# Query weights loaded ahead of the final norm, and the final norm written to other buffers than the residual tile

## The edit

The four loads of query weights move out of `phase_B` into `load_wq`. It is called ahead of `phase_A(0)` for the first group, and between `phase_D(g)` and `phase_E(g)` for the others. `phase_E` no longer writes `xg`: the residual sum and the final norm go to four scratch buffers of `phase_A` (`u_sb` and `v_sb` for the first tile, `tmpA` and `tmpB` for the second), which now lie side by side in one allocation of the same total size, and the outputs are stored from there. The two tiles use separate columns of `st`.

```diff
--- before.py
+++ after.py
@@ -219,10 +219,11 @@
     tb16 = sb("tb16", [P, D], BF16)
     hT = sb("hT", [P, 8, 128], BF16)
     p_sb = sb("p_sb", [P, 2, 512])
-    u_sb = sb("u_sb", [P, 512])
-    v_sb = sb("v_sb", [P, 512])
-    tmpA = sb("tmpA", [P, 512])
-    tmpB = sb("tmpB", [P, 512])
+    atmp = sb("atmp", [P, 4, 512])
+    u_sb = atmp[:, 0, :]
+    v_sb = atmp[:, 1, :]
+    tmpA = atmp[:, 2, :]
+    tmpB = atmp[:, 3, :]
     dTb = sb("dTb", [P, 512], BF16)
     vnb = sb("vnb", [P, 512], BF16)
     st = sb("st", [P, 64])
@@ -548,9 +549,6 @@
         h2T = h2T2[:, par]
         H2K = [("h2T", par, 0), ("h2T", par, 1)]
         ALLG = [("G", b) for b in range(64)]
-        for qq in range(4):
-            A("sp", lambda e, qq=qq: e.dma_start(out=wqb[:, qq], in_=wqs_d[qq]), reads=["wqs"],
-              writes=[("G", b) for b in range(qq * 8, qq * 8 + 8)], dma_key=("wqb", qq))
         A("dve", lambda e: e.memset(bar[:, 0:1], 0.0), reads=BTMPK, writes=BTMPK + BKEYS)
         AB1 = [("arB1", s) for s in range(4)]
         AB2 = [("arB2", s) for s in range(4)]
@@ -827,22 +825,28 @@
         for j in range(2):
             ti = g * 2 + j
             XJ = ("xg", par, j)
-            xj = xg[:, j, :]
+            x3 = atmp[:, 2 * j:2 * j + 2, :].rearrange("p a n -> p (a n)")
+            XK = ["u_sb", "v_sb"] if j == 0 else ["tmpA", "tmpB"]
+            c0 = 48 + 4 * j
             for n in range(2):
-                A("dve", lambda e, n=n, j=j: e.tensor_tensor(out=xg[:, j, n * 512:(n + 1) * 512],
-                                                             in0=ps[j * 2 + n][:],
-                                                             in1=xg[:, j, n * 512:(n + 1) * 512], op=ALU.add),
-                  writes=[XJ], excl=[PB(j * 2 + n)])
-            A("act", lambda e, xj=xj: e.activation(out=tb16[:], in_=xj, func=AF.Square, accum_out=st[:, 48:49]),
-              reads=[XJ], writes=["tb16", ("st", 48)])
-            rstd_from(48, 1.0 / D, (49, 50, 51))
-            A("dve", lambda e, xj=xj: e.scalar_tensor_tensor(out=xj, in0=xj, scalar=st[:, 51:52], in1=nfin[:],
-                                                             op0=ALU.mult, op1=ALU.mult),
-              reads=[("st", 51), "nfin"], writes=[XJ])
-            A("sp", lambda e, xj=xj, ti=ti: e.dma_start(out=out_d[ti * 128:(ti + 1) * 128, :], in_=xj),
-              reads=[XJ], dma_key=("ost", j))
-
-
+                A("dve", lambda e, n=n, j=j, x3=x3: e.tensor_tensor(out=x3[:, n * 512:(n + 1) * 512],
+                                                                    in0=ps[j * 2 + n][:],
+                                                                    in1=xg[:, j, n * 512:(n + 1) * 512], op=ALU.add),
+                  reads=[XJ], writes=[XK[n]], excl=[PB(j * 2 + n)])
+            A("act", lambda e, x3=x3, c0=c0: e.activation(out=tb16[:], in_=x3, func=AF.Square,
+                                                          accum_out=st[:, c0:c0 + 1]),
+              reads=XK, writes=["tb16", ("st", c0)])
+            rstd_from(c0, 1.0 / D, (c0 + 1, c0 + 2, c0 + 3))
+            A("dve", lambda e, x3=x3, c0=c0: e.scalar_tensor_tensor(out=x3, in0=x3, scalar=st[:, c0 + 3:c0 + 4],
+                                                                    in1=nfin[:], op0=ALU.mult, op1=ALU.mult),
+              reads=[("st", c0 + 3), "nfin"], writes=XK)
+            A("sp", lambda e, x3=x3, ti=ti: e.dma_start(out=out_d[ti * 128:(ti + 1) * 128, :], in_=x3),
+              reads=XK, dma_key=("ost", j))
+
+    def load_wq():
+        for qq in range(4):
+            A("sp", lambda e, qq=qq: e.dma_start(out=wqb[:, qq], in_=wqs_d[qq]), reads=["wqs"],
+              writes=[("G", b) for b in range(qq * 8, qq * 8 + 8)], dma_key=("wqb", qq))
 
     def merge(l1, l2):
         n1, n2 = len(l1), len(l2)
@@ -872,10 +876,13 @@
             for a_, kw_ in lm:
                 pg.add(*a_, **kw_)
 
+    load_wq()
     phase_A(0)
     merged([lambda: phase_B(0), lambda: phase_C(0)], (lambda: phase_A(1)) if NGRP > 1 else None)
     for g in range(NGRP):
         phase_D(g)
+        if g + 1 < NGRP:
+            load_wq()
         phase_E(g)
         if g + 1 < NGRP:
             merged([lambda g=g: phase_B(g + 1), lambda g=g: phase_C(g + 1)],
```

## What the kernel has to compute

```python
def _peer(h, w_q, keys, u_tab, v_tab):              # T = B*S tokens, blocks of 128
    def block(xc):
        q = (xc @ w_q).reshape(PEER_TOKEN_BLOCK, PEER_HEADS, 2, PEER_D_HALF)
        s = jnp.einsum('chpd,pkd->chpk', q, keys)
        s1, i1 = lax.top_k(s[:, :, 0], PEER_TOPK)
        s2, i2 = lax.top_k(s[:, :, 1], PEER_TOPK)
        ...
        cv, ci = lax.top_k(cand, PEER_TOPK)
        ...
        gate = jax.nn.softmax(cv.astype(jnp.float32), axis=-1).astype(xc.dtype)
        ...
        act = jax.nn.gelu(jnp.einsum('cd,ckd->ck', xc, u_sel), approximate=False)
        return jnp.einsum('ck,ckd->cd', gate * act, v_sel)
    ...

def reference(x, norm_mix, w_in, ...):
    for l in range(DEPTH):
        h = _rmsnorm(x, norm_mix[l])
        z = h @ w_in[l]
        ...
        x = x + mixed @ w_out[l]
        h2 = _rmsnorm(x, norm_ffn[l])
        x = x + _peer(h2, peer_wq[l], peer_keys[l], peer_u[l], peer_v[l])
    return _rmsnorm(x, norm_final)
```

## Baseline

| what | value |
|---|---|
| time, median of 3 runs | 9044.66 us (9024.26 to 9305.65) |
| the profiled execution | 8991.81 us, span 8990.2 us |
| PE busy | 5530.9 us, 62% of the span |
| DVE busy | 4843.3 us, 54% |
| ACT busy | 2971.8 us, 33% |
| chain that ended last, by engine | PE 33%, DVE 26%, DMA 24%, ACT 10% |
| query weight loads (L552) | 64 of 1024 KB, median 9.7 us to landing |
| x loads (L421) | 32 of 512 KB, median 12.8 us to landing |

### One profiled run, no edit

How to read it: one execution, slowest core, us unless ns; L and a number is a source line. 1 busy time by engine, 2 the same in 40 slices (tenths; PEclk the granted TensorE clock), 3 DMA queues, 4 the chain that set the end, 5 groups by cost and what they waited for, 6 DMA issues and landing times.

```text
span 8990.2 us, 116198 instructions; the slowest of 8 cores (8949.9 to 8990.2 us)
## 1 busy us (share of the span) xinstructions
PE 5530.9 (62%) x35672; PEld 3614.3 (40%) x35672; DVE 4843.3 (54%) x11932; ACT 2971.8 (33%) x4990; POOL 0.4 (0%) x5
## 2 busy tenths in 40 slices
PE   1334483847658393856748384765839385674838
PEld 1333252524435262534525252443526253452525
DVE  2223738365563837465473836556383746547383
ACT  0223424224252523325242422425242332524242
POOL 0000000000000000000000000000000000000000
PEclk8556696978869596877869697887959687786959
DMA  8994180725427081634618072543708163451818
GB/s 252 325 326 138 54 260 24 236 92 157 163 87 241 11 280 47 199 121 130 198 53 271 14 241 87 164 156 95 234 17 282 39 208 113 137 189 59 265 40 265
DMA packets 691424, 1409.43 MB, mean 157 GB/s; under 512 B 76672, under 2 KB 80896, under 8 KB 681600
## 3 DMA queue, kind: packets, MB, share of 16 engines
q1 hardware_dynamic: 690816, 1402.00, 48.4%
HBM read 1313.62 MB, written 88.08 MB: 156 GB/s over the span
## 4 chain that ended last, share of the span: by engine, by line
PE 33%; DVE 26%; DMA 24%; ACT 10%; issue 5%; SPq 2%; DVEq 0%; ACTq 0%
DMA s_arB<-uts 15%; PE ps L791 13%; PE ps L815 12%; ACT s_rep L706 4%; DMA s_G<-peer_u 4%; DVE s_OH L720 3%; DMA s_xg<-x 2%; PE ps L744 2%; DMA s_G<-peer_v 2%; PE ps L564 2%; DVE s_arB L672 2%; DVE s_G L675 2%; DVE s_arB L668 2%; DVE s_OH L733 2%; PE ps L431 1%
## 5 line engine op out<-in xcount | busy, mean ns | idle before, releaser
L810 DVE TENSOR_TENSOR s_ga<-s_gl,s_G 128x256 bf16<-128x256 f32 x2048 | 1228.8, 600 | 2639.5 <-PE ps L815 2572.8
L791 PE MATMUL ps<-s_h2T,s_arB 128*128 128x256 bf16 x16384 | 2140.0, 274 | 186.7 <-DMA s_arB<-uts 178.9
L815 PE MATMUL ps<-s_arB,s_ga 128*128 128x512 bf16 x8192 | 2104.4, 379 | 24.3 <-DVE s_ga L810 24.3
L791 PEld LDWEIGHTS ps<-s_h2T,s_arB 128*128 128x128 bf16 x16384 | 1570.9, 98 | 930.1 <-ACT s_gl L807 307.1
L807 ACT ACTIVATE s_gl<-ps 128x256 f32<-128x256 f32 x2048 | 785.5, 384 | 3012.8 <-PE ps L791 3012.6
L744 PE MATMUL ps<-s_OH 128*128 128x128 bf16 x4096 | 636.3, 284 | 908.0 <-DVE s_OH L729 430.8
L815 PEld LDWEIGHTS ps<-s_arB,s_ga 128*128 128x128 bf16 x8192 | 797.9, 98 | 571.8 <-issue 43.5
L744 PEld LDWEIGHTS ps<-s_OH 128*128 128x128 bf16 x4096 | 379.1, 123 | 1210.2 <-ACT s_G L750 531.1
L706 ACT CAST s_rep<-s_abg 128x1536 bf16<-128x1536 f32 x512 | 753.5, 1475 | 0.0
L750 ACT CAST s_G<-ps 128x512 bf16<-128x512 f32 x1024 | 598.5, 588 | 344.6 <-PE ps L744 338.3
L720 DVE TENSOR_TENSOR s_OH<-s_iota_rep,s_abg 128x1024 bf16<-128x1024 bf16 x512 | 623.0, 1217 | 11.3 <-PE ps L744 9.4
(11 more groups left out here) (112 smaller groups left out, 4815.4 us busy)
## 6 DMA issues: line engine op xcount, KB each, us to landing
s_arB<-uts SPq DMA_DIRECT2D x2048, 256.0 KB, 4.5
s_arB<-vs SPq DMA_DIRECT2D x2048, 256.0 KB, 4.2
s_G<-peer_u SPq DMA_DIRECT2D x128, 512.0 KB, 15.1
s_G<-peer_v SPq DMA_DIRECT2D x128, 512.0 KB, 16.0
s_G<-wqs SPq DMA_DIRECT2D x64, 1024.0 KB, 9.7
uts<-s_G SPq DMA_DIRECT2D x128, 256.0 KB, 14.3
vs<-s_G SPq DMA_DIRECT2D x128, 256.0 KB, 14.4
s_xg<-x SPq DMA_DIRECT2D x32, 512.0 KB, 12.8
```

The lines of the kernel that those rows point to most:

```text
L791: A("pe", lambda e, s=s, kk=kk, bank=bank: e.matmul(ps[bank][:, 0:TG], lhsT=ut_v[s][:, kk, :], rhs=h2T[:, kk, :], start=(kk == 0), stop=(k ...
L810: A("dve", lambda e, r2=r2, a=a: e.tensor_tensor(out=ga[:, r2, :], in0=gl[:, r2, :], in1=G[:, a:TG * 128:128], op=ALU.mult), reads=[("gl", ...
L815: A("pe", lambda e, s=s, r2=r2, tt=tt, n=n, a=a: e.matmul(ps[tt * 2 + n][:], lhsT=ga[:, r2, tt * 128:(tt + 1) * 128], rhs=vt_v[s][:, n * 5 ...
```

## Expected

The prediction took the transfer queue to bound the kernel at the 15 borders: 137 us gained there against 12 us lost at the start, net about 125 us from 9044.66, gave 8910 us, range 8850 to 8985.

## Timing with the edit

Run time went down by 0.85%.

The change made the kernel 0.85% faster: the ratio of the time after to the time before is 0.9915, 95% interval 0.9888 to 0.9941, over 32 runs of each kernel. The medians are 8964.61 us (8907.18 to 9187.88) after and 9153.58 us (8984.38 to 9435.05) before; single executions scatter by more than the effect, so the ratio is the result, and the experiments are read by the lengths of stages in the traces. The ratio compares fast executions alone, while the medians also hold those in which the cores of a die ran slower at a lower granted clock, and so they lie 2.1% apart. The profiled execution after took 8935.87 us (before 8991.81).

The account below looks back on a forecast made before the run.

Parts of the forecast that it names:

- x, not the weights, sets the border: At group borders, TensorE stands at the transposes of x, so x, landing about 9 us earlier, sets the gain.
- 9 us a border: Gain from x landing earlier: 9 us at 14 borders and 11 us at the last, which has no x; 137 us.
- the 5.77 MB of weights, stores and x: Border queue after the change: 4.19 MB of weights, two stores and one x tile, from 3895.2 to near 3912.
- The cost at the start: Before the first group, the first x tile queues behind 4.19 MB of weights with nothing to hide it: 12 us lost.
- The forecast 125 us: Whole kernel: 137 us gained at the borders against 12 us lost at the start, net about 125 us, 1.4%.

## Looking back

### Why the prediction was right in direction and too large

- **Main cause.** The change made the kernel 0.85% faster because the query weights no longer stand behind the final norm's stores: they are issued 11.3 us earlier (0.1 instead of 11.4 us after the expert loop), the next x tile lands 8.0 us earlier (27.0 to 19.0), the top-k begins 8.6 us earlier (35.1 to 26.5) and the next loop 6.2 us earlier (275.9 to 269.7). With the weights moved alone the 15 borders, which lasted 4088 us before and 3990 after, gave 76 of the 98.5 us; with the final norm moved to other buffers alone they gave none (4092 us).
- **x, not the weights, sets the border: right.** The prediction said that x stays behind 4.19 MB of weights in the one queue and limits the gain to 9 us. The top-k gained 8.6 us, although the first query matmul gained 12.2. With x issued ahead of three quarters of the weights it landed at 7.6 us instead of 19.0, and the borders fell by another 157 us. The Trainium skill, in "DMA: Bandwidth & Descriptors", section "Queues, rings and completion order", says that each DMA engine consumes the descriptors of a ring in their order. The trace agrees: x takes 8.1 us to land behind weights and stores, and 4.0 us when it is issued after the weights and the first store have landed, in the kernel with the weights moved alone.
- **The step that failed: 9 us a border, carried unchanged from x to the next loop.** The prediction counted 9 us at 14 borders and 11 at the last, 137 us. Measured were 6.2 at 14 borders and 11.6 at the last, 98.5 us. Of the missing 38 us about 25 were lost to the order of the instructions, a cost that the prediction put at nothing. The program merges two instruction lists by their lengths. With the four loads gone from one list, the instructions of the other moved against it. From the begin of the top-k to the next loop, a stretch of 240.8 us before and 243.2 after, VectorE now waits 26.7 us for ScalarE instead of 22.4, and 2 us less for TensorE: 34 us lost at 14 borders. From the landing of x to the top-k the new order is 0.6 us quicker, which gives 8 back. With the old relative order put back into the change the stretch took 240.9 us, and the borders together 23 us less. At the last border nothing is merged, and the stretch hardly changed (200.4 us to 200.7). Most of the rest, 14 us, is x itself: it landed 8.0 us earlier, not 9. The prediction let the 5.77 MB of weights, stores and x pass at 345 GB/s, so that x would land 16.8 us after the loop; it landed at 19.0, about 305 GB/s. Why the queue was slower is not shown.
- **The cost at the start: right in kind, too small.** The first x tile now stands behind the weights with nothing to hide it. Predicted 12 us, measured 16.4: x landed 19.3 us after the issue of the setup's last store instead of 6.0, which is 13.3 us, and from there to the first loop it took 332.7 us instead of 329.6, about 3 more. Most of these go with the changed order: with the old order put back it was 330.3. With only the first load put back behind x, 14.5 of the 16.4 us came back.
- **The sum.** 98.5 minus 16.4 is 82 us, 0.9% of the mean span before of 8967.2 us, and the measured ratio says 0.85% (0.6 to 1.1). The forecast 125 us, 1.4%, was too large by about 25 us for the order, 14 for x and 4 at the start. Its time, 8910 us, was counted from 9044.66 us, a median of three runs, where 32 runs gave 9153.58; that the median after, 8964.61, lies within 8850 to 8985 is therefore no support for it.
- **The expert loops.** They were 24 us longer in the profile of the change (3807 us against 3783). That is no effect that could be shown: with the weights at their old place and only the final norm moved they took 3837 us, at the same granted clock in the loops (0.99 to 1.00). A small lengthening by the early weights is not excluded either.

The time by which the kernel with x ahead of the weights is faster as a whole was not settled, nor whether the freed buffers give 22 us on top of the early weights or nothing.

### What to carry to other kernels

Where transfers share one queue, price each load by what stands ahead of it and not by what it waits for: a load whose dependency is removed can land at the same time as before, and the small load that the next stage's in-order engines need first belongs ahead of the large one. When instruction lists are merged by their lengths, taking even a few entries out changes the order on every engine; keep the order fixed, or count a changed one as a second change. A load moved to the front helps only where it has something to hide behind, so look at the first iteration apart from the others: here it cost 16.4 us against 98.5 gained.

### What was not expected of the hardware

In one execution the expert loops of neighbouring cores agree and those of different pairs need not: in the kernel with only the final norm moved to other buffers, cores 0 and 1 took 3855 and 3853 us for their 16 loops, cores 2 and 3 3802 and 3806, cores 4 and 5 3884 and 3879, cores 6 and 7 3815 and 3801. The mean landing time of an expert tile went along: 4.50 and 4.50, 4.38 and 4.41, 4.58 and 4.57, 4.39 and 4.41 us. The Trainium skill, in "HBM Reference", section "Specifications (TRN2)", says that two cores of a pair share the bandwidth of their memory; the pairs in this trace fit that, but no run here had one core of a pair alone.
